# The samples' new states: a product on GpSimd and a sum on VectorE, replaced by short fused operations on VectorE

## The diff under test

VectorE computes old state x decay + PSUM itself, in 16 operations of 64 columns for each block, with the decay as a scale per partition. The new states get four buffers in place of two. GpSimd's product goes. The load into an old state's buffer waits for VectorE's update of four blocks earlier in place of GpSimd's product. The first gather waits for the stores of blocks 12 and 13 and for the update of block 15, in place of the stores of blocks 14 and 15; the wait for these two stores is now VectorE's, before its clearing of `place`.

```diff
-        hnew = hT.rearrange("p (s b) c -> p s b c", s=2)
+        hnew = [v.rearrange("p (b c) -> p b c", b=4) for v in (area(T0 + 3072, 1024), area(T0 + 4096, 1024), gain[:, 0, :], area(15360, 1024))]
...
-        hnew_out = [signal(f"state_stored{i}") for i in range(2)]
+        hnew_out = [signal(f"state_stored{i}") for i in range(4)]
...
             def store_state(blk):
                 sp.wait_ge(*dve_done.at(("hnew", blk)))
                 sp.dma_start(O["sample_ssm"][blk // 2, :, 4 * (blk % 2):4 * (blk % 2) + 4, :],
-                             hnew[:, blk % 2, :, :]).then_inc(*hnew_out[blk % 2].mark(blk, 16))
+                             hnew[blk % 4]).then_inc(*hnew_out[blk % 4].mark(blk, 16))
...
             def load_state(blk):
                 if blk >= 4:
-                    sp.wait_ge(*pool_done.at(("h0s", blk - 4)))
+                    sp.wait_ge(*dve_done.at(("hnew", blk - 4)))
                     sp.wait_ge(*full_at(("inter", 2, blk // 2 - 2)))
...
                 for q in range(2):
                     blk = 2 * g + q
-                    dve.wait_ge(*pool_done.at(("h0s", blk)))
+                    dve.wait_ge(*h0_in[blk % 4].at(blk))
+                    if blk < 2:
+                        dve.wait_ge(*hfin_out.at(1))
+                    elif blk >= 4:
+                        dve.wait_ge(*hnew_out[blk % 4].at(blk - 4))
                     for c in range(2):
-                        bank, rows = filled(dve, ("hupd", blk, c)), hnew[:, q, 2 * c:2 * c + 2, :]
-                        freeing(dve.tensor_tensor(rows, rows, bank.rearrange("p (b n) -> p b n", b=2), ALU.add), ("hupd", blk, c))
+                        bank = filled(dve, ("hupd", blk, c))
+                        for k in range(8):
+                            b, cols = 2 * c + k // 4, slice(64 * (k % 4), 64 * (k % 4) + 64)
+                            ins = dve.scalar_tensor_tensor(hnew[blk % 4][:, b, cols], h0[blk % 4][:, b, cols],
+                                                           ec[:, blk, 8 * c + k:8 * c + k + 1], bank[:, 64 * k:64 * k + 64],
+                                                           ALU.mult, ALU.add)
+                        freeing(ins, ("hupd", blk, c))
                     tell(("hnew", blk))
...
+            for blk in (14, 15):
+                dve.wait_ge(*hnew_out[blk % 4].at(blk))
             s(dve.memset(place, 0.0), dve_done, "place_zero")
...
-                    pool.wait_ge(*freed("ec"))
-                    for q in range(2):
-                        blk = 2 * g + q
-                        pool.wait_ge(*h0_in[blk % 4].at(blk))
-                        if blk < 2:
-                            pool.wait_ge(*hfin_out.at(1))
-                        else:
-                            pool.wait_ge(*hnew_out[q].at(blk - 2))
-                        s(pool.tensor_tensor(hnew[:, q, :, :].rearrange("p b (h c) -> p (b h) c", c=64),
-                                             h0[blk % 4].rearrange("p b (h c) -> p (b h) c", c=64),
-                                             spread(ec[:, blk, :], 64), ALU.mult), pool_done, ("h0s", blk))
...
-            for blk in (14, 15):
-                pool.wait_ge(*hnew_out[blk % 2].at(blk))
+            for blk in (12, 13):
+                pool.wait_ge(*hnew_out[blk % 4].at(blk))
+            pool.wait_ge(*dve_done.at(("hnew", 15)))
```

## What the kernel has to compute

```python
def step(h, inp):
    xdt_c, da_c, b_c, c_c = inp
    cum = jnp.cumsum(da_c, axis=1)
    ...
    tail = jnp.exp(cum[:, -1:] - cum)
    h = h * jnp.exp(cum[:, -1])[..., None, None] + jnp.einsum('bsgn,bsgh,bsghp->bghpn', b_c, tail, xdt_c)
    return h, y
...
# afterwards each token goes through 128 experts (8 heads x 16), rows gathered from two tables
ue = expert_u[idx]
ve = expert_v[idx]
act = jax.nn.gelu(jnp.einsum('td,thkd->thk', xb, ue).astype(f32))
```

## Where the time went without the edit

| | us |
|---|---|
| time, median of 3 runs | 2394.55 (2387.63 to 2395.38) |
| profiled execution, its own time | 2391.57 |
| its span in the trace | 2389.8 |
| VectorE busy | 1565.4 (66%) |
| TensorE (PE) busy | 1700.4 (71%) |
| GpSimd (POOL) busy | 1342.8 (56%) |

### One profiled run, no edit

One profiled execution on the slowest core, in us unless ns is written; L12 is line 12 of the kernel. 1 busy time (PEld: TensorE's weight loads), 2 busy tenths in 40 slices (PEclk: granted clock), 3 DMA queues, 4 the chain that ended last, 5 costly groups with the idle time before them and its releaser, 6 DMA issues. The chain is left out here.

```text
span 2389.8 us, 22905 instructions
## 1 busy us (share of the span) xinstructions
PE 1700.4 (71%) x7437; PEld 748.8 (31%) x7437; DVE 1565.4 (66%) x3812; ACT 279.9 (12%) x694; POOL 1342.8 (56%) x1496
## 2 busy tenths in 40 slices
PE   7999799493546666178778586786867765656678
PEld 4577567333401100022334133361225210001112
DVE  2388776999887984952634998878966466433311
ACT  2133211001100000011201111111112000000000
POOL 0011653355667777765665456754545547777774
PEclk9999899696777666589899797897878876899999
DMA  4331247399999999999999999999999999999997
GB/s 165 119 129 71 96 166 267 140 399 405 421 419 419 419 419 420 420 400 421 420 420 420 400 401 404 420 421 410 422 416 407 411 422 393 419 420 420 420 407 305
DMA packets 217239, 853.87 MB, mean 357 GB/s; under 512 B 25248, under 2 KB 27360, under 8 KB 201120
## 3 DMA queue, kind: packets, MB, share of 16 engines
q0 software_dynamic: 184320, 671.17, 69.3%
q1 hardware_dynamic: 32800, 181.23, 19.1%
HBM read 840.03 MB, written 12.17 MB: 357 GB/s over the span
## 5 line engine op out<-in xcount | busy, mean ns | idle before, releaser
L2141 DVE SCALAR_TENSOR_TENSOR arena<-arena,banks 128x1024 f32<-128x1024 f32 x640 | 764.7, 1219 | 417.6 <-DMA arena<-peer_u,arena 410.8
L1077 PE MATMUL banks<-arena 128*32 128x512 f32 x2560 | 688.5, 705 | 375.1 <-DMA arena<-peer_v,arena 370.3
L2491 POOL DMA_INDIRECT arena<-peer_u,arena x640 | 606.8, 948 | 359.2 <-issue 156.0
L2491 POOL DMA_INDIRECT arena<-peer_v,arena x640 | 609.1, 952 | 324.5 <-issue 175.3
L1077 PEld LDWEIGHTS banks<-arena 128*32 128x32 f32 x2560 | 92.6, 116 | 852.7 <-DMA arena<-peer_v,arena 682.4
L885 PE MATMUL banks<-wring,uT 128*128 128x512 f32 (+3 forms) x448 | 206.0, 606 | 14.5 <-DMA wring<-o_blocks 6.8
L563 PE MATMUL banks<-cst,arena 128*128 128x128 f32 (+2 forms) x349 | 62.6, 335 | 175.0 <-DVE arena L2157 100.3
L639 PE MATMUL banks<-uT,wring 128*128 128x320 f32 x512 | 139.1, 433 | 0.0
L885 PEld LDWEIGHTS banks<-wring,uT 128*128 128x128 f32 (+1 forms) x448 | 74.9, 176 | 152.1 <-issue 145.0
L2423 POOL COPY arena<-arena 128x3 f32<-128x3 f32 x32 | 6.0, 188 | 205.2 <-ACT arena L1420 205.2
L563 PEld LDWEIGHTS banks<-cst,arena 128*128 128x128 f32 (+2 forms) x349 | 48.6, 173 | 221.9 <-issue 79.3
(11 more groups left out here) (272 smaller groups left out, 1899.6 us busy)
## 6 DMA issues: line engine op xcount, KB each, us to landing
wring<-query_blocks SPq DMA_DIRECT2D x40, 1024.0 KB, 8.4
wring<-in_blocks SPq DMA_DIRECT2D x24, 1024.0 KB, 6.9
wring<-q_blocks SPq DMA_DIRECT2D x18, 1024.0 KB, 11.0
wring<-out_blocks SPq DMA_DIRECT2D x16, 1024.0 KB, 7.9
wring<-ple_gate_blocks SPq DMA_DIRECT2D x12, 1024.0 KB, 8.3
arena<-peer_u,arena POOLq DMA_INDIRECT x640, 11.4
arena<-peer_v,arena POOLq DMA_INDIRECT x640, 11.1
out_sample_ssm<-arena SPq DMA_DIRECT2D x16, 512.0 KB, 4.0
```

Of the source, the lines that this page charges most:

```text
L1077: mm = pe.matmul(sums(t, at, half), place_of(t, at), rows_buf[:, k, half * 512:(half + 1) * 512], start=at < spots(t), stop=False, skip_gr ...
L2141: dve.scalar_tensor_tensor(rows_buf[:, k, :], rows_buf[:, k, :], 1.0, u_now, ALU.mult, ALU.mult, accum_out=pact[:, n % 2, at:at + 1]).then ...
L2491: pool.indirect_dma_start(rows_buf[:, k, :], None, tables[kind], bass.IndirectOffsetOnAxis(ap=rows, axis=0))\
```

## Timing with the edit

Run time stayed within half a per cent, up by 0.50%.

| | before | changed |
|---|---|---|
| time, median of 9 runs each | 2393.64 us (2387.63 to 2397.5) | 2405.08 us (2398.48 to 2416.03) |
| ratio to the kernel before | | 1.0050, 95% interval 1.0035 to 1.0065 |
| profiled execution, its own time | 2391.57 us | 2407.6 us |
| its span | 2389.8 us | 2405.8 us |
| VectorE busy | 1565.4 us | 1585.5 us |

A forecast was written before the change was run, and what follows sets the result against it. VectorE was taken to limit the later sample steps, with the gathers following at a fixed pace. The terms +9 - 8 - 3.5 = -2.5 us gave about 2392 us, range 2380 to 2404.

The forecast's parts named there:

- What bounds the stretch: Later sample steps: VectorE is the limit, busy 30.42 of 32.00 us; the first three of eight steps hide added time.
- The added time, forecast as 9 us: VectorE's block update: sixteen short operations take 2.3 us against 1.4, 0.9 us more per block, 9 us over ten blocks.
- this way of losing: Scale read or short PSUM start not overlapping: 0.21 us an operation, ten blocks 20 us more, 2403 us; slower given 0.19.
- The time given back by GpSimd's silence: Without GpSimd's sixteen products, VectorE's SBUF-only operations no longer stretch in the sample steps: 8 us less.
- the 3.2 us forecast for them: Four 512-column VectorE products, averaging 1483 ns beside GpSimd's products against 0.69 us least disturbed, give back 3.2 us.
- The other 5 us of the forecast: Other VectorE operations stretched by GpSimd's products give back 5 us, by estimate.
- The earlier first gather: After the scan, the first gather waits for the last update, not block 15's store: 3.5 us earlier.
- The fixed pace: Expert gathers after the scan run at a fixed pace, so VectorE time moving the first gather counts one for one.

## Looking back

### Why the prediction was wrong

**Main cause.** The prediction had the time unchanged (2.5 us less). The changed kernel is 11.4 us slower (ratio 1.0050, 1.0035 to 1.0065), mainly because each of the sixteen short operations by which VectorE now updates a block costs 0.20 us from start to start, where 0.14 had been forecast. About 0.06 us of it is the reading of a scale per partition, and the operation before does not hide it. With a constant scale and nothing else altered, a block took 2.31 us in place of 3.28, the last update came 9.7 us earlier and the time fell to 2398.06 us. A second term was wrong too: 3.5 us had been counted as gained from an earlier first gather, and nothing came of it.

**What bounds the stretch: right.** VectorE was said to be the limit in the last five of the eight sample steps, and to have room in the first three. The two traces bear it out: counted from TensorE's first projection, the fourth step's first update came at 73.20 us before and 72.96 after, and the last update ended at 141.75 and 152.09 us. Ten blocks pay, six are free. In these five steps VectorE was busy 65.28 of 68.55 us before and 75.85 of 79.13 us after, idle for 3.3 us both times.

**The added time, forecast as 9 us: the step that failed.** The cost of a short operation was taken from 1024- and 512-column operations as 0.07 us fixed and 1.04 ns a column, 0.14 us for 64 columns. That is what the short operations cost with a constant scale: 0.14. The operations behind the estimate were no guide to a scale per partition. The 1024-column one was called the same operation as the new one, but in the kernel its scale is the constant 1.0 (`dve.scalar_tensor_tensor(rows_buf[:, k, :], rows_buf[:, k, :], 1.0, u_now, ...`), and the add has no scale at all. From block to block the measured time is 3.51 us against 1.63 before, so ten blocks add 18.8 us: 9.7 of them are the scale (3.28 - 2.31 us a block), and the remaining 9.1 are the 9 us of the forecast. The prediction had named this way of losing, with 0.21 us an operation and an end at 2403 us, and had given a slower kernel a chance of 0.19. It left open which of two things fails to overlap, the scale or the start from PSUM. With the PSUM operand taken away and the scale kept, sixteen undisturbed operations still took 3.35 us, so it is the scale.

**The time given back by GpSimd's silence, forecast as 8 us: right.** With VectorE's two adds as before and no product on GpSimd, the last update ended at 133.11 us against 141.75 and 141.47, 8.5 us earlier. In the last five steps the same 186 instructions of VectorE were busy 57.14 us in place of 65.28. The four 512-column products took 692 ns each in place of 1483, which is the 3.2 us forecast for them. The other 5 us of the forecast had been worked out from no row; that they came out is partly luck. The Trainium skill, page "SBUF — State Buffer", section "SBUF: two separate sides", states that a VectorE operation with two SBUF inputs and a GpSimd operation that reads SBUF share a port pair as an exclusive lock. The traces agree: sixteen short operations with both tensors in SBUF took 4.42 us beside three GpSimd products and 3.35 without, and with one tensor in PSUM 3.28 beside the same products.

**The earlier first gather, forecast as 3.5 us: wrong.** It did start earlier after the last update, 1.27 us in place of 3.79. But the gathers run over 14 buffers that VectorE empties, and VectorE, which has other work to finish first, began its first expert product about 15 us after the last update in both kernels (483.99 - 469.07 = 14.92 before, 497.14 - 481.99 = 15.15 after):

```profile
483.99 1.22 DVE L2141 SCALAR_TENSOR_TENSOR arena<-arena,banks 128x1024 f32<-128x1024 f32 x1
```

```profile
497.14 1.22 DVE L2150 SCALAR_TENSOR_TENSOR arena<-arena,banks 128x1024 f32<-128x1024 f32 x1
```

GpSimd only waited longer for a buffer, 3.41 us in place of 0.93 ahead of the 24th gather, and the 25th gather stood 36.21 us behind the last update against 35.94. With the old wait put back it stood 35.97 us behind. The term is nil. The fixed pace that the prediction gave to the gathers is borne out: from the 25th to the 40th it was 25.11 us before and 25.09 after.

**The sum with measured terms.** +18.8 - 8.5 - 0 = +10.3 us, which is the difference of the traces (152.09 - 141.75) and lies in the timed interval of +8 to +16 us. The profiled spans differ by 16.0 us: 2.6 us of it lie ahead of the sample steps and 3.1 behind the last update. A second execution of the unchanged kernel also started these steps 3.0 us later than its first. Behind the last update the spans went on for 1920.7 and 1919.5 us in two traces of the kernel before and for 1923.8 us in the changed one; in the changed kernel's variants it was 1921.0 to 1925.1 us. Whether a part of that belongs to the change stays open.

**How much is the shape.** The same states by one 1024-column product and two 512-column adds on VectorE took 2.89 us a block and 2398.99 us in all, though this form passes every column twice. In the Trainium skill, page "VectorE: DVE Perf Modes", the section on the TRN2 errata says that operations with a source in SBUF pay a fixed cost each, so small tiles pay it per tile, and advises tiles of 512 elements or more. The runs agree that there is such a cost: a 64-column operation with a constant scale took 0.14 us from start to start, of which 64 columns at 1.04 ns are 0.07. But this cost alone did not make the wide form the cheaper one. With a constant scale the sixteen short operations took 2.52 us a block, less than the 2.89 of the wide form; only with a scale per partition did they take 3.51.

**None of the measured forms on VectorE paid.** VectorE was the limit, and putting the product there added more than the 8.5 us that GpSimd's silence gave back. The last update ended at 142.40 us with a constant scale (which leaves the decay out), at 146.48 with the wide form and at 152.09 in the changed kernel, against 141.75 and 141.47 in the kernel before.

### What to carry to other kernels

A fused operation saves a pass and pays a fixed part for every piece. Here a piece of 64 columns cost 0.07 us by the slope of 1.04 ns a column, 0.14 us in all with a constant scale and 0.20 us with a scale per partition, and the last 0.06 us decided against the fused form. Cost a short operation from one that is as short and takes the same kinds of operands, the scale included, not by scaling a long one down. Before work is moved to the engine that is the limit, compare what it adds there with what the move gives back. When the wait of a producer is shortened, look one buffer ring further: if the consumer sets when buffers come free, the time saved turns into another wait.

### What the runs showed of the hardware

- A scale per partition, in place of a constant, lengthened a 64-column operation of VectorE from 212 to 276 ns, and the start-to-start time by as much, from 0.14 to 0.20 us.
- A product on GpSimd stretched operations of VectorE that had both tensors in SBUF: 692 to 1483 ns on average for a 512-column product. Adds from PSUM stayed at 687 ns with and without it.
- The work ahead of the sample steps, the same in all kernels, ended anywhere from 327.3 to 332.7 us. Counted from a common event, two traces of the kernel before agreed to 0.3 us in 141.5, while their starts of the same stretch lay 3.0 us apart.
